# Hybrid DeltaNet and retention layer on eight cores: output weights and first residual rows loaded during retention, and the first group's projections made in its last steps

## The edit

hT stays allocated to the end, and what the FFN needs is laid into its rows. The columns of the far chunks, free once the far steps of `sums` of p = 1 have read them, take wo's first half, w_out on its way in (wstage) and the first four residual rows (x1[0]); wo's second half lies in rwk; the three wst tiles lie in own columns that the outputs have passed. SyncE starts w_out once the far values of p = 1 are projected, and the residual rows as staging rows come free. VectorE scales w_out in eight pieces, four in `sums` and four in `outs` of p = 1. GpSimd issues the first three wst tiles in steps 2, 4 and 6 of `outs`. Blocks 0, 1 and 2 are projected in the three draining steps, with their norms and two of their turns behind; block 3 follows. The barrier is split: an engine drains and signals, and waits for the others only ahead of the FFN's matmuls. Groups are taken from the last rows to the first (rows_of), as retention ends in that order.

```diff
-        esM = contextlib.ExitStack()
-        hT = SB(esM, "hT", [128, 8, T], BF16)
+        hT = SB(top, "hT", [128, 8, T], BF16)
...
+        rwk = SB(top, "rwk", [128, 8, 512], BF16)
+        fsq = SB(top, "fsq", [128, DM], BF16)
+        fss = [SB(top, "fss%d" % i, [128, 4], F32) for i in range(2)]
...
+        far = [hT[:, k, OWN1 * 128:NCH * 128] for k in range(8)]
+        wo = [far[4 + k // 2][:, (k % 2) * DM:(k % 2 + 1) * DM] for k in range(4)]
+        wo += [rwk[:, 2 * k:2 * k + 2, :].rearrange("p a x -> p (a x)") for k in range(4)]
+        wstage = [far[k].bitcast(F32) for k in (6, 7, 0, 1, 2, 3, 6, 7)]
+        fxn = [hT[:, :, i * 128:(i + 1) * 128] for i in range(2)]
+        wst = [hT[:, :, c:c + 512].rearrange("p k (h x) -> p k h x", h=2) for c in (1792, 1280, 768)]
...
-        wst = [SB(top, "wst%d" % i, [128, 8, 2, 256], BF16) for i in range(3)]
-        x1 = [SB(top, "x1%d" % i, [128, 4, DM], F32) for i in range(2)]
-        aT = SB(top, "aT", [128, 22, 512], BF16)
-        fsq = SB(top, "fsq", [128, DM], BF16)
-        fss = [SB(top, "fss%d" % i, [128, 4], F32) for i in range(2)]; oss2 = [SB(top, "oss2%d" % i, [128, 4], F32) for i in range(2)]
-        fxn = [SB(top, "fxn%d" % i, [128, DM], BF16) for i in range(2)]
+        x1b = SB(top, "x1b", [128, 4, DM], F32)
+        x1 = [[far[bb].bitcast(F32) for bb in range(4)], [x1b[:, bb, :] for bb in range(4)]]
+        aTb = SB(top, "aTb", [128, 6, 512], BF16)
+        aT = [hT[:, j, 256:768] for j in range(8)]
+        aT += [far[6 + j // 4][:, (j % 4) * 512:(j % 4 + 1) * 512] for j in range(8)]
+        aT += [aTb[:, j, :] for j in range(6)]
+        oss2 = [SB(top, "oss2%d" % i, [128, 4], F32) for i in range(2)]
         sg = [SB(top, "sg%d" % i, [128, 512], BF16) for i in range(3)]
         ob = [SB(top, "ob%d" % i, [128, DM], F32) for i in range(2)]
-        wstage = [x1[1][:, i, :] for i in range(3)]
-        wstage += [aT[:, 4 * i:4 * i + 4, :].rearrange("p a x -> p (a x)").bitcast(F32) for i in range(5)]
...
+        def through(e, k):
+            e.drain().then_inc(*stage.up((k, e.real is None)))
+
         def end_of(e, k):
-
-            e.drain().then_inc(*stage.up((k, e.real is None)))
+            through(e, k)
             e.wait_ge(stage.sem, 4 * k)
+
+        def rows_of(blk):
+            return (3 - blk // 4) * 512 + blk % 4 * 128
...
-            sp.wait_ge(stage.sem, 4 * 3)
-            sp.dma_start(fgrow[:], rowc[:, RO_FG:RO_FG + DM]).then_inc(*d_row.dma("fg"))
+            sp.wait_ge(*r_v.at(1, (NCH - OWN1) // 2))
             for k in range(8):
+                if k >= 6:
+                    sp.wait_ge(*wo_dve.at("wo", k - 6))
                 sp.dma_start(wstage[k], wov[:, k, :]).then_inc(*d_wo[k].dma(("wo", k)))
             for bb in range(4):
-                sp.dma_start(x1[0][:, bb, :], xo[bb * 128:(bb + 1) * 128, :]).then_inc(*d_x1[bb].dma(bb))
+                sp.wait_ge(*wo_dve.at("wo", 2 + bb))
+                sp.dma_start(x1[0][bb], xo[rows_of(bb):rows_of(bb) + 128, :]).then_inc(*d_x1[bb].dma(bb))
+            sp.wait_ge(stage.sem, 4 * 3)
             for j in range(2):
                 sp.dma_start(ob[j][:], wfov[:, j, :]).then_inc(*d_ob[j].dma(("wfo", j)))
-            sp.wait_ge(*wo_dve.at("staged"))
+            sp.dma_start(fgrow[:], rowc[:, RO_FG:RO_FG + DM]).then_inc(*d_row.dma("fg"))
             for bb in range(4):
-                sp.dma_start(x1[1][:, bb, :], xo[(4 + bb) * 128:(5 + bb) * 128, :]).then_inc(*d_x1[4 + bb].dma(4 + bb))
+                sp.dma_start(x1[1][bb], xo[rows_of(4 + bb):rows_of(4 + bb) + 128, :]).then_inc(*d_x1[4 + bb].dma(4 + bb))
...
+                if p and i >= NO:
+                    pe_outproj(pe, i - NO)
+                    if i > NO:
+                        pe_normT(pe, i - NO - 1)
...
+                else:
+                    pe.wait_ge(*wo_dve.at("wo", 7))
+                    pe.wait_ge(*r_qrot.at(1, NO - 1))
+                    pe.wait_ge(*r_yT.at(1, 1))
...
         def pe_ffn(pe):
-            pe.wait_ge(*wo_dve.at("staged"))
-            for bb in range(4):
-                pe_outproj(pe, bb)
-                if bb:
-                    pe_normT(pe, bb - 1)
+            pe_outproj(pe, 3)
+            pe_normT(pe, 2)
             pe_normT(pe, 3)
+            pe.wait_ge(stage.sem, 4 * 3)
             for grp in range(4):
                 pe.wait_ge(*f_ha.at(grp * 4 + 3))
...
+                if p and i >= NO:
+                    act_norm(act, i - NO)
+                    if i > NO:
+                        act_h2T(act, i - NO - 1)
...
         def act_ffn(act):
-            for bb in range(4):
-                act_norm(act, bb)
-                act_h2T(act, bb)
+            act_norm(act, 3)
+            act_h2T(act, 2)
+            act_h2T(act, 3)
+            act.wait_ge(stage.sem, 4 * 3)
...
+                if p and 0 <= u - 12 < 4:
+                    dve_wo(dve, u - 12)
...
+                if p and 0 <= i < 4:
+                    if i == 0:
+                        dve.wait_ge(*r_v.at(1, NS - 1))
+                    dve_wo(dve, 4 + i)
+                if p and i >= NO:
+                    if i > NO + 1:
+                        dve_h2T(dve, i - NO - 2)
+                    if i > NO:
+                        dve_xn(dve, i - NO - 1)
+                    dve_x1(dve, i - NO)
+
+        def dve_wo(dve, k):
+            dve.wait_ge(*d_wo[k].at("wo", k))
+            dve.scalar_tensor_tensor(wo[k], wstage[k], csmf[:, 24 + k // 4:25 + k // 4], g1row[:], ALU.mult, ALU.mult).then_inc(*wo_dve.up(("wo", k)))
 
...
         def dve_ffn(dve):
-            for k in range(8):
-                dve.wait_ge(*d_wo[k].at("wo", k))
-                m = dve.scalar_tensor_tensor(wo[:, k, :], wstage[k], csmf[:, 24 + k // 4:25 + k // 4], g1row[:], ALU.mult, ALU.mult)
-            m.then_inc(*wo_dve.up("staged"))
-            for bb in range(4):
-                dve_x1(dve, bb)
-                dve_xn(dve, bb)
-                dve_h2T(dve, bb)
+            dve_h2T(dve, 1)
+            dve_xn(dve, 2)
+            dve_x1(dve, 3)
+            dve_h2T(dve, 2)
+            dve_xn(dve, 3)
+            dve_h2T(dve, 3)
+            dve.wait_ge(stage.sem, 4 * 3)
             for grp in range(4):
...
+                if p and i in (2, 4, 6):
+                    pool.wait_ge(*r_z.at(p, i - 1))
+                    pool_wst(pool, i // 2 - 1)
...
         def pool_ffn(pool):
-            for t in range(44):
-                if t >= 3:
-                    pool.wait_ge(*ffu.at("wst", t - 3))
-                for half in range(2):
-                    c = half * DFF + (t % 11) * 256
-                    pool.dma_start(wst[t % 3][:, :, half, :], wfiv[:, :, c:c + 256]).then_inc(*d_wst[t % 3].dma(t))
+            for t in range(3, 44):
+                pool.wait_ge(*ffu.at("wst", t - 3))
+                pool_wst(pool, t)
+
+        def pool_wst(pool, t):
+            for half in range(2):
+                c = half * DFF + (t % 11) * 256
+                pool.dma_start(wst[t % 3][:, :, half, :], wfiv[:, :, c:c + 256]).then_inc(*d_wst[t % 3].dma(t))
 
 
```

More of the change, by code:

```diff
@@ L323, in build @@
         gC = SB(esE, "gC", [128, 12], F32)
-        rwk = SB(esE, "rwk", [128, 8, 512], BF16); rwq = SB(esE, "rwq", [128, 8, 512], BF16)
+        rwq = SB(esE, "rwq", [128, 8, 512], BF16)
         kown = SB(esE, "kown", [128, NOWN, 2, 128], BF16); vown = SB(esE, "vown", [128, NOWN, 2, 128], BF16)
@@ L346, in build @@
         esE.close()
-        esM.close()
-        wo = SB(top, "wo", [128, 8, DM], BF16)
+        far = [hT[:, k, OWN1 * 128:NCH * 128] for k in range(8)]
[4 more added lines that the diff above has]
+        wst = [hT[:, :, c:c + 512].rearrange("p k (h x) -> p k h x", h=2) for c in (1792, 1280, 768)]
         fgrow = SB(top, "fgrow", [128, DM], F32)
         wfo = SB(top, "wfo", [128, 22, DM], BF16)
-        wst = [SB(top, "wst%d" % i, [128, 8, 2, 256], BF16) for i in range(3)]
-        x1 = [SB(top, "x1%d" % i, [128, 4, DM], F32) for i in range(2)]
-        aT = SB(top, "aT", [128, 22, 512], BF16)
-        fsq = SB(top, "fsq", [128, DM], BF16)
-        fss = [SB(top, "fss%d" % i, [128, 4], F32) for i in range(2)]; oss2 = [SB(top, "oss2%d" % i, [128, 4], F32) for i in range(2)]
-        fxn = [SB(top, "fxn%d" % i, [128, DM], BF16) for i in range(2)]
+        x1b = SB(top, "x1b", [128, 4, DM], F32)
[5 more added lines that the diff above has]
+        oss2 = [SB(top, "oss2%d" % i, [128, 4], F32) for i in range(2)]
         sg = [SB(top, "sg%d" % i, [128, 512], BF16) for i in range(3)]
         ob = [SB(top, "ob%d" % i, [128, DM], F32) for i in range(2)]
-        wstage = [x1[1][:, i, :] for i in range(3)]
-        wstage += [aT[:, 4 * i:4 * i + 4, :].rearrange("p a x -> p (a x)").bitcast(F32) for i in range(5)]
         d_cst = sig("d_cst"); d_lmf = sig("d_lmf"); const = sig("const"); stage = sig("stage")
@@ L512, in sp_program @@
                 sp.wait_ge(*o_ok.at(blk))
```

(69 more changed lines are left out.)

## What the kernel has to compute

```python
h_lat = modulate(rms_norm(x, norm_mix_g), sh1, sc1)          # h_ctx likewise
p = concatenate([h_ctx, h_lat], axis=1) @ w_in                # one input projection
# A: gated DeltaNet, 4 heads, both directions
o_gdn = rms_norm(o_f + o_b, gdn_norm_g) * silu(z)
# B: retention, 4 heads, both directions, rotary q and k
o_ret = head_group_norm(r_f + r_b, ret_norm_g) * silu(rg)
y = concatenate([o_gdn, o_ret], axis=-1)
x = x + g1 * (y[:, CTX_LEN:] @ w_out)                         # output projection, residual
h2 = modulate(rms_norm(x, norm_ffn_g), sh2, sc2)
gate, up = split(h2 @ w_ffn_in, 2)
x = x + g2 * ((silu(gate) * up) @ w_ffn_out)                  # SwiGLU, residual
out = rms_norm(x, final_g)
```

## Where the time went without the edit

| | |
|---|---|
| time, median of 3 (lowest to highest) | 1833.98 us (1832.44 to 1834.65) |
| the profiled execution's own time, and its span | 1833.23 us, 1831.5 us (cores 1808.9 to 1831.5) |
| TensorE busy | 1599.1 us (87%), weight loads 1007.7 us |
| VectorE, ScalarE, GpSimd busy | 1008.2, 885.9, 558.0 us |
| DMA | 136.66 MB, mean 75 GB/s |
| PE in tenths, slices 24 to 32 of 40 | 9 7 2 7 9 8 9 9 9 |
| granted clock in tenths, the same slices | 9 9 5 8 9 9 9 9 9 |

### One profiled run, no edit

One profiled execution on the slowest core, in us unless ns is written; L12 is line 12 of the kernel. 1 busy time (PEld: TensorE's weight loads), 2 busy tenths in 40 slices (PEclk: granted clock), 3 DMA queues, 4 the chain that ended last, 5 costly groups with the idle time before them and its releaser, 6 DMA issues. The chain is left out here.

```text
span 1831.5 us, 35648 instructions; the slowest of 8 cores (1808.9 to 1831.5 us)
## 1 busy us (share of the span) xinstructions
PE 1599.1 (87%) x14174; PEld 1007.7 (55%) x14174; DVE 1008.2 (55%) x2653; ACT 885.9 (48%) x2265; POOL 558.0 (30%) x766
## 2 busy tenths in 40 slices
PE   6448999999999999899966977972798999999998
PEld 1445567667766776556745866861343444444443
DVE  0442367887798779766763585584454232232212
ACT  1853466777677667654463382372342243243211
POOL 0011243354425333322225675672011011011110
PEclk9568999999999999999977997995899999999999
DMA  9650100100100000223405101006899599598691
GB/s 282 224 126 1 18 2 8 13 8 2 12 9 8 2 8 2 70 93 102 131 1 74 24 1 24 1 1 175 169 207 203 125 118 119 123 123 111 98 121 47
DMA packets 156628, 136.66 MB, mean 75 GB/s; under 512 B 22320, under 2 KB 139824, under 8 KB 156464
## 3 DMA queue, kind: packets, MB, share of 16 engines
q0 software_dynamic: 118816, 55.68, 25.4%
q1 hardware_dynamic: 37648, 78.70, 12.9%
HBM read 181.65 MB, written 8.39 MB: 104 GB/s over the span
## 5 line engine op out<-in xcount | busy, mean ns | idle before, releaser
L137 DVE CAST_PREDICATED yT<-lm,bank 128x256 bf16<-128x256 uint8 (+1 forms) x728 | 281.1, 408 | 125.5 <-PE bank L106 121.7
L106 PE MATMUL bank<-yT,wst 128*128 128x512 bf16 x1408 | 316.3, 386 | 8.8 <-DMA wst<-w_fi 7.1
L106 PEld LDWEIGHTS bank<-yT,wst 128*128 128x128 bf16 x1408 | 138.9, 99 | 179.7 <-issue 27.4
L115 ACT CAST Xs<-bank 128x256 bf16<-128x256 f32 x624 | 206.3, 377 | 46.0 <-PE bank L106 43.0
L146 POOL DMA_DIRECT2D wst<-w_fi x88 | 77.8, 889 | 439.8 <-PE bank L106 437.7
L106 PE MATMUL bank<-hT,wqk 128*128 128x512 bf16 (+2 forms) x736 | 203.8, 368 | 1.2 <-ACT Lrow L115 1.2
L121 DVE TENSOR_TENSOR aT<-bank,sg 128x512 bf16<-128x512 f32 x88 | 60.8, 691 | 227.6 <-PE bank L106 195.6
L106 PEld LDWEIGHTS bank<-yT,Xs 128*128 128x128 bf16 x1248 | 103.3, 97 | 134.3 <-ACT Xs L115 86.1
L106 PE MATMUL bank<-yT,Xs 128*128 128x64 bf16 x1248 | 155.9, 196 | 19.8 <-ACT Xs L115 16.8
L106 PE MATMUL bank<-yT,Mn 128*128 128x128 bf16 x1248 | 157.9, 223 | 8.9 <-DVE yT L137 1.7
L112 ACT ACTIVATE sg<-bank 128x512 bf16<-128x512 f32 x88 | 52.5, 597 | 229.9 <-PE bank L106 229.7
(11 more groups left out here) (243 smaller groups left out, 3360.0 us busy)
## 6 DMA issues: line engine op xcount, KB each, us to landing
wst<-w_fi POOLq DMA_DIRECT2D x88, 512.0 KB, 9.4
xt<-xs SPq DMA_DIRECT2D x34, 512.0 KB, 6.3
ob<-w_fo SPq DMA_DIRECT2D x22, 512.0 KB, 8.1
kT<-ada_w SPq DMA_DIRECT2D x8, 1024.0 KB, 5.1
vtok<-ada_w SPq DMA_DIRECT2D x8, 1024.0 KB, 5.2
x<-xo SPq DMA_DIRECT2D x16, 512.0 KB, 9.7
out<-ob SPq DMA_DIRECT2D x16, 512.0 KB, 2.7
adw<-ada_w SPq DMA_DIRECT2D x2, 2048.0 KB, 13.5
```

The costliest lines, as they stand in the source:

```text
L106: return self.carry(self.real.matmul(out, lhsT, rhs, start=start, stop=stop)) if self.real else Nothing()
L115: return self.carry(self.real.copy(out, in_)) if self.real else Nothing()
L137: return self.carry(self.real.copy_predicated(out, mask, data)) if self.real else Nothing()
```

## On the chip

Run time went down by 1.1%.

The changed kernel takes 1814.38 us, before 1833.85 us in the same runs: ratio 0.989, 95% interval 0.9871 to 0.991, some 20 us less. In some executions of either kernel four of the cores are several per cent slower; the times given are medians of all executions, the ratios and their intervals leave those out, so a ratio can differ a little from that of the two times. The profiled execution took 1813.41 us, its slowest core 1811.7 us.

What follows compares the result with a forecast made beforehand. The stretch between retention and FFN was taken as a serial chain bound by no engine, the output steps as bound by VectorE. Sum: -28.5 - 5 + 5.2 + 3 - 3.5 - 2 + 2 = -28.8, so 1805 us, between 1793 and 1817.

Steps and rivals of the forecast that it cites:

- The main cause: Between retention and FFN: fetching and scaling output weights early takes fetch, meeting and scaling off the serial chain of 56.9 us.
- The blocks under retention's draining steps: The four blocks still form a chain but start among retention's draining steps; 5 us taken off and no more.
- 28.5 for fetch, meeting and scaling: Ahead of the four blocks, before 1274.86: the 28.5 us of fetch, meeting and scaling go off the chain whole.
- 2 for matmuls at a better clock: Blocks' first 32 matmuls: 0.27 us each where FFN's took 0.25; 2 us more taken off.
- 5.2 us for four scalings on VectorE: Output steps, bound by VectorE: four of the eight scalings, 1.3 us each, all on the path, add 5.2 us.
- 3 for GpSimd's issues: Output steps: GpSimd issues six transfers of 0.89 us, 5.3 us, of which 3 us reach the path.
- they hide their four scalings: Retention's sums: the other four of VectorE's eight scalings hide there and add nothing.
- The clock term: FFN's first 50 us: with the idle stretch gone, half of the 7 us lost to the clock returns, 3.5 us off.
- The 0.86: Clock the prediction took for FFN's first 50 us, said to cost 7 us.
- The waits: FFN's first group: faster matmuls meet the same weight tile transfers, so 2 us of waiting are added.
- Again three ahead: FFN's first group needs as many weight tiles as before, with three again issued ahead.
- The strongest way to the other side: Inserted VectorE and GpSimd work waits for transfers; second-pair output steps grow 4 us each, FFN waits, 1842 us; slower 0.03.

## Afterwards

### Why the direction and the range were right, and the gain a third smaller than summed

Forecast were 28.8 us less (1805 us, 1793 to 1817); measured were some 20 less, 1814.38 against 1833.85 us, ratio 0.989.

**The main cause: the early fetch of the output weights. Right.** The prediction had the fetch, the meeting and the scaling go off the chain. With the output weights fetched and scaled after the meeting again, and the blocks behind retention, but all else as in the changed kernel, the kernel took 1836.11 us against 1836.35 before (ratio 0.9997): all of the gain was gone. With only the blocks put behind retention and the early fetch kept, the ratio was 0.9933, and the stretch from retention's last key-query products to the first FFN matmul was 39.1 us, against 58.8 with the late fetch and 62.0 before. So the early fetch takes 19.7 us off that stretch. It costs retention 7.0 us of scalings and contention, so net it is worth some 12 us of the kernel's gain of 20; the blocks laid under retention give the remaining 8 (0.9933 against 0.989).

**The blocks under retention's draining steps: right in kind, too small.** The prediction took 5 us for them. Put behind retention they cost 39.1 - 29.2 = 9.9 us. In the changed kernel the first block's projection starts 0.43 us behind the key-query products, in idle time of TensorE.

**The whole stretch to the FFN: a little too much.** The prediction's terms for it, 28.5 for fetch, meeting and scaling, 5 for the overlap and 2 for matmuls at a better clock, make 35.5; measured were 62.0 - 29.2 = 32.8. The term that was mis-sized is the 28.5. It was counted from a transpose at 1246.39 that the prediction took for retention's last; the last starts at 1250.75, and those 4.4 us are retention's own and stay. Measured for fetch, meeting and scaling are 32.8 - 9.9 = 22.9 us. Of these, 19.7 are the difference between the late and the early fetch with the blocks behind retention in both. The other 3.2 lie between the kernel before and the late fetch: TensorE's one long wait for the output weights was 23.5 us before and 19.5 there, where no FFN input weights travelled beside them; whether that is the reason was not tried. The 2 for the clock was not measured alone.

**What retention pays: named right, 2 us too low.** Forecast were 5.2 us for four scalings on VectorE in the output steps, 3 for GpSimd's issues, and nothing in the sums. Measured: 7.9 in the output steps and 2.3 in the sums, 10.2 instead of 8.2.

The output steps took 59.4 us before and 67.8 in the changed kernel on the average of the eight cores. With GpSimd's issues left in but the output weights fetched and scaled after the meeting they took 63.5; with the scalings left in but the issues taken after retention, 63.5 too. So issues and scalings cost some 4 us each, more than the 3 and less than the 5.2. (On the slowest cores alone: 60.0, 67.9, 63.0 and 63.4.) VectorE was read as what bounds these steps, but with both burdens TensorE's longest waits were for GpSimd, 9.2 us for its `q`, where they had been 8.9 for VectorE's `qkm`. GpSimd carries more than the issues: beside the four scalings two pairs of its multiplies took 2.38 and 2.40 us instead of 1.41 and two single ones 2.13 instead of 1.16, 3.9 us in all; with the scalings cut to 8 of 1024 columns, the single ones took 1.16 again.

The assumption that failed in the sums is that they hide their four scalings. With all scalings cut to 8 of 1024 columns the sums took 67.9 instead of 69.2 us. Most of that is contention between VectorE and GpSimd, which the prediction had at nothing: with the second factor of the sums' scalings taken from PSUM instead of SBUF the sums took 68.2, and one step followed the other after 3.74 us instead of 3.90 (before: 3.72). Another part shows at the end of the sums, where TensorE waits 2.65 us for the states, and 2.85 with the factor from PSUM, where it had waited 2.01.

**The FFN: the step that failed.** The prediction took back 3.5 us for the clock and added 2 for waits, 1.5 us less in sum. The FFN took 528.7 us where it had taken 528.2 (over the eight cores 524.0 to 529.1, before 522.4 to 528.2). The clock term was too large and did not reach the time. The 0.86 that it was worked out from is that of a stretch which begins 3.3 us ahead of the FFN; over FFN's own first 50 us the clock was 0.89 and rose to 0.94. Before, four of the cores already had 0.94 or 0.95 there, and their FFN took 522.4 to 526.2 us against 524.2 to 528.2 on the four with 0.88 or 0.89, on average 1.5 us less.

The waits were too small. On the slowest core those for FFN weight tiles grew from 7.1 to 12.6 us, 5.5 more and not 2. Over all cores they were 6.4 to 9.9 us before and 5.3 to 12.6 after; on the four cores where they stayed at 5.3 to 6.0, TensorE waited another 1.4 to 3.3 us in the first group for VectorE's scaling of FFN output weights, which no core did before. The traces show a likely reason, which no run tried alone: the first FFN output weights and the second group's residual rows were issued 43.2 and 28.4 us ahead of the FFN before, and 6.5 and 5.2 us after, so that they travel beside the FFN's input weights (the DMA engines moved 194 GB/s in the first 50 us, before 159). The prediction counted only the weight tiles.

**"Again three ahead": right only because the issues were put into retention.** With the three first tiles issued after retention the FFN started 4.5 us earlier, but waited 12.46 us for a tile, had a clock of 0.84 in its first 50 us and took 542.4 us; the kernel was slower than the changed one, ratio 0.9921 against 0.989. Before, the tiles were issued at 1252.76, 50.6 us ahead of the FFN; once the idle stretch between is gone, that head start has to come from elsewhere. The prediction priced only what the issues cost.

**The strongest way to the other side** was that work inserted in order waits for its transfers and holds retention up by 4 us a step. With the scalings narrow but all their waits kept, the output steps took 63.1 us, and 63.0 with neither scalings nor these transfers in them: the transfers were always there in time. VectorE's waits in the changed kernel's output steps name no transfer.

**What remains** of the miss is 2.4 us of lead, the time before the changed part, which spreads by 13 to 14 us over the cores of one execution, before and after alike. The terms add up: 2.7 (stretch to the FFN) + 2.0 (retention) + 2.0 (FFN) + 2.4 (lead) = 9.1, and 28.8 - 9.1 = 19.7. That the time stays inside the range is in part luck, as two misses took each other back: had the overlap been worth the 5 us that were forecast and not 9.9, the kernel would by these numbers have taken some 1819 us, 2 above the range.

How much of the time all eight scalings cost is open: the spans of the profiled executions say 2.8 us, the ratios 8.6.

### What to carry to other kernels

Idle time between two phases is often a fetch that begins only at their meeting; look in it for memory that the earlier phase has already done with, and issue there. But that idle time was also the head start of every other transfer: whoever closes it must move those issues too, even at a price, as here 4.5 us paid for 13.7, and look for those left where they were. And work laid under a busy stretch is free only where the engine that takes it has slack in each step, and where it does not slow another engine beside it, as here GpSimd's multiplies. Both are read from the engines' own timelines and not from who leads the stage.

### What the runs showed of the hardware

A VectorE scaling with both tensors in SBUF slowed GpSimd's multiply beside it from 1.04 to 1.90 us and was slowed itself from 1.27 to 1.43 us; with its second factor in PSUM, neither was. The Trainium skill, page SBUF — State Buffer, section Who interferes with whom, states that a VectorE instruction with two SBUF inputs contends with a GpSimd instruction that reads SBUF. By that rule this is what should be seen, and the trace agrees. I had put no such term into the sum; it was worth some 1 us in the sums. In the output steps it added 3.9 us to GpSimd's multiplies; what that cost the steps was not tried alone.

The stretch to the FFN was 57.4 to 63.4 us over the eight cores before and 29.2 to 29.6 after. Before, four cores that came late to it (lead over 1111 us) needed 62.0 to 63.4, the others 57.4 to 58.4. With the late fetch in the changed kernel the same split is there, 57.6 to 58.8 us on the four cores with a lead over 1111 us and 54.3 to 55.2 on the others. What made those four slower was not tried.
